# An RWKV-7 decoder layer on eight cores: earlier first loads, later clears, another order of the block ahead of the FFN, norm weights ahead of the root

## The chip, the cores and the metric

The kernel runs on all 8 cores of one Trainium2 chip (TRN2). Each core runs the same program on its own window of the tokens. The metric is the device time of the slowest core, in microseconds; a time of a kernel is the median over its runs.

## What is computed

One layer (DEPTH 1, so the mixer is RWKV-7 time mixing), model width 1024, 2048 tokens, 16 heads of 64, float32:

```
y   = rms_norm(x) * g0                       # then xx = shift(y) - y
k,v,r = (y + xx*mu) @ w_k, w_v, w_r          # each with its own mu
decay, a, g from low-rank products (LoRA) of the mixed y
for every token and head:                    # a recurrence over 2048 tokens
    S = S*decay + (S a) b^T + v k^T ;  out = S r
att = (group_norm(out)*ln_w + ln_b + bonus) * g
h   = x + rms_norm(att @ w_o) * g1
y2  = rms_norm(h) * g2
f   = (silu(causal_conv3(y2 @ w_gate)) * (y2 @ w_up)) @ w_out     # D_FF = 2816
out = h + rms_norm(f) * g3
```

## The kernel before

Core c gets a window of 2048 tokens that ends with its own 256 (zeros stand in front for the early cores). It computes keys, values and the recurrence over the whole window, and receptance, gate, w_o and the FFN only for its own tokens and two ahead of them. Matrix products are done as three products of a rounded ("high") part and the rest ("low"): `PASSES` = high x high, high x low, low x high. ScalarE makes the high part by a copy, VectorE or GpSimd the low part by a subtraction.

The engines' programs are written out by hand, one list per engine, tied by semaphores. Between stages stands a block border, which every engine must reach. The credited semaphores start at 64, which GpSimd adds one by one (`credit`, L195) in a block of its own.

1. **Constants** (`constants`, L204): ten small loads, TensorE turns them, VectorE copies them.
2. **Keys and values** (`project_keys_values`, L270): eight tiles of 256 tokens, then the values. SP loads x (L383), panels 0 to 3 of w_k (L392), the LoRA weights (L396), then panels 4 to 7, each when the high and low part of the panel four before is taken. The first tile: ScalarE squares x (L624), takes the root (L630), scales (L635) and makes the high panels (L649); TensorE transposes (L1037); VectorE takes y (L835), shifts (L851), blends (L857, `blend`), makes the low halves (L925, `low_first`) and the low panels 4 to 7 (L939); GpSimd makes low panels 0 to 3 (L539, `low_panel`), scales the LoRA weights (L548, L552) and makes the low part of w_a (L555). TensorE's key products (L1050) and head sums (L1061) follow. SP issues the second tile of x behind the w_a loads (L411, L412), which wait for the first late low panel.
3. **Own tokens** (`project_own`, L1141): receptance, gate and bonus; eight stores of rows (L1210) to memory, read again in stage 4 (L1629). SP waits for all of them at the end.
4. **Recurrence** (`recur`, L1367): 16 chunks of 128 tokens, two groups of heads half a period apart, in ticks written out in tables. Per chunk an inverse is built by doubling (b, m16, t, u, w, wT), then solved. Its buffers are cleared first: z and zc by GpSimd (L1535), att_b, att_k, u16, eps and centre by VectorE (L1769 to L1773), and each engine waits for all of it (`wait_set_up`). GpSimd's tT (L1544) and m_lo (L1550) stand on the way of the first inverse.
5. **w_o, FFN and output** (`finish_tokens`, L1968): three blocks of 128 tokens: TensorE `project(n)` (L2086) and `turn(n)` (L2096), ScalarE squares and roots (L2180, L2183, L2191, L2193), VectorE scales (L2261), adds (L2265), normalises (L2283), takes the turned block (L2287) and makes its low part (L2291). Then 22 FFN steps `into`/`outof` (L2117, L2123, L2134). At the end ScalarE squares, VectorE scales (L2329) and adds (L2334), SP stores (L2062).

## Time and profile before

| | us |
|---|---|
| median of 3 runs (1532.83, 1533.76, 1557.51) | 1533.76 |
| the profiled execution | 1530.7 |
| its span on the slowest core (core 1) | 1529.0 |
| spans of the eight cores | 1508.5 to 1529.0 |

| engine, core 1 | busy us | share |
|---|---|---|
| TensorE (PE) | 1336.4 | 87% |
| TensorE weight loads (PEld) | 1186.0 | 78% |
| VectorE (DVE) | 975.9 | 64% |
| ScalarE (ACT) | 795.5 | 52% |
| GpSimd (POOL) | 561.8 | 37% |

The stages of core 1 by their first TensorE work: keys from 48.0, values from 450.5, own tokens from 648.3, recurrence from 700.8, w_o from 1269.7, FFN from 1321.0, the last store issued at 1525.4. A line of the timeline has the start, the duration (from the first start to the last end where it merges several, "x8"), the engine, the line of the kernel, the operation and its tiles; brackets hold the idle time of the engine before it and who ended it. "PEclk" is the granted TensorE clock, 1.00 being 2.4 GHz and 0.50 being 1.2 GHz.

### The profile page before, as it was taken

The numbers are of one execution on the slowest core, as the hardware profiler recorded it, in microseconds if no ns is written. First come the engines' busy times: TensorE is split into PE (matmuls) and PEld (weight loads), VectorE is DVE, ScalarE is ACT, GpSimd is POOL, SyncE is SP. The second block draws the span as 40 slices with busy tenths as digits, with TensorE's granted clock in tenths as the row PEclk, the third lists the DMA queues.
The fourth block names the chain that finished last, engine by engine and source line by source line (L and its number), as shares of the span: only waits on it lengthen the run. The fifth ranks groups of instructions, "written<-read, shape, count | busy, mean of one in ns | idle before, by whom it ended". The sixth has DMA issues, their size and how long they took to land. (4 is left out here: it accounts for less than half of the span.)

```text
span 1529.0 us, 36577 instructions; the slowest of 8 cores (1508.5 to 1529.0 us)
## 1 busy us (share of the span) xinstructions
PE 1336.4 (87%) x15026; PEld 1186.0 (78%) x15026; DVE 975.9 (64%) x1502; ACT 795.5 (52%) x1436; POOL 561.8 (37%) x486
## 2 busy tenths in 40 slices
PE   1599899889989999894999999999989977699996
PEld 0588888778877788683898888889878746699885
DVE  3337866886799723164766767667666625667776
ACT  2346666666665322332666676666654424444443
POOL 3213313331465422643444354443533420134432
PEclk9999999999999999996999999999999978899998
DMA  4324532443456852286112222123211007166550
GB/s 126 96 56 108 117 91 92 118 113 93 135 158 192 209 158 96 71 264 216 58 58 86 69 75 85 58 85 107 78 57 43 29 28 222 58 186 184 165 165 28
DMA packets 151763, 169.52 MB, mean 111 GB/s; under 512 B 8798, under 2 KB 134958, under 8 KB 151598
## 3 DMA queue, kind: packets, MB, share of 16 engines
q1 hardware_dynamic: 151598, 167.18, 37.2%
q8 instruction: 121, 1.98, 0.5%
q14 instruction: 44, 0.36, 0.1%
HBM read 115.11 MB, written 52.04 MB: 109 GB/s over the span
## 5 line engine op out<-in xcount | busy, mean ns | idle before, releaser
L1544 POOL TENSOR_TENSOR tT<-att_b,masks_memory 128x1024 f16<-128x1024 f32 x32 | 75.9, 2371 | 258.0 <-DVE att_b L1742 258.0
L1703 DVE CAST_PREDICATED t<-masks_memory,bank_inv 128x512 f16<-128x512 uint32 x128 | 90.7, 709 | 117.7 <-PE bank_inv L1871 117.5
L1645 ACT ACTIVATE u<-bank_inv 128x512 f16<-128x512 f32 x192 | 114.7, 598 | 60.7 <-PE bank_inv L1852 50.2
L563 POOL TENSOR_TENSOR arena<-arena 128x256 f32<-128x256 f32 x64 | 51.9, 811 | 235.8 <-ACT arena L704 214.9
L2070 POOL TENSOR_TENSOR w_split<-w_raw,w_split 128x1024 fp32r<-128x1024 f32 x22 | 76.2, 3464 | 169.3 <-ACT w_split L2167 169.3
L1050 PE MATMUL pK<-mix_even,weights 128*128 128x256 f32 x768 | 117.3, 305 | 18.4 <-issue 18.4
L1050 PE MATMUL pK<-mix_odd,weights 128*128 128x256 f32 x768 | 121.3, 311 | 0.9 <-POOL mix_odd L572 0.9
L1050 PEld LDWEIGHTS pK<-mix_even,weights 128*128 128x128 f32 x768 | 105.0, 198 | 22.1 <-issue 18.7
L1050 PEld LDWEIGHTS pK<-mix_odd,weights 128*128 128x128 f32 x768 | 107.8, 202 | 5.3 <-POOL mix_odd L572 1.1
L1703 DVE CAST_PREDICATED tT<-masks_memory,bank_inv 128x512 f16<-128x512 uint32 x128 | 90.6, 708 | 8.2 <-PE bank_inv L1871 8.1
L857 DVE SCALAR_TENSOR_TENSOR mix_raw<-mix_raw,vec,y_both 128x256 f32<-128x256 f32 x128 | 87.6, 748 | 0.6
L1852 PE MATMUL bank_inv<-t,m 128*128 128x64 f16 x1280 | 65.2, 194 | 12.0 <-DVE t L1703 10.0
L2117 PEld LDWEIGHTS bank_f<-y_split,w_split 128*128 128x128 f32 x528 | 66.4, 192 | 11.2 <-DVE w_split L2241 7.0
L2117 PE MATMUL bank_f<-y_split,w_split 128*128 128x258 f32 x528 | 69.5, 288 | 4.9 <-DVE y_split L2291 3.1
L572 POOL TENSOR_TENSOR mix_odd<-mix_raw,mix_odd 128x1024 fp32r<-128x1024 f32 x16 | 43.7, 2732 | 81.3 <-ACT mix_odd L645 81.3
L1645 ACT ACTIVATE res<-bank_sol 128x512 bf16<-128x512 f32 x96 | 57.3, 597 | 25.4 <-PE bank_sol L1876 16.7
L662 ACT ACTIVATE keys_t<-pK 128x256 f32<-128x256 f32 x64 | 24.5, 383 | 86.9 <-PE pK L1050 86.8
L851 DVE TENSOR_TENSOR mix_raw<-y_both 128x2048 f32<-128x2048 f32 x16 | 38.4, 2400 | 47.6 <-POOL mix_even L572 28.5
L2134 PE MATMUL bank_f<-w_split,mix_odd 128*128 128x512 f32 x264 | 66.4, 401 | 2.5 <-DVE mix_odd L2297 2.5
L1550 POOL TENSOR_TENSOR m_lo<-att_b,m 128x1024 f16<-128x1024 f32 x32 | 68.2, 2132 | 0.0
L2241 DVE TENSOR_TENSOR w_split<-w_raw,w_split 128x2048 fp32r<-128x2048 f32 x22 | 50.4, 2292 | 27.7 <-ACT w_split L2163 27.7
L2123 PE MATMUL bank_f<-y_split,w_split 128*128 128x256 f32 x528 | 66.7, 282 | 0.0
(310 smaller groups left out, 3822.1 us busy)
## 6 DMA issues: line engine op xcount, KB each, us to landing
scratch_rows<-arena SPq DMA_DIRECT2D x64, 386.0 KB, 3.8
w_raw<-in_ffn_w_in_dram SPq DMA_DIRECT2D x44, 512.0 KB, 5.4
first_rows<-scratch_rows SPq DMA_DIRECT2D x16, 772.0 KB, 4.6
rows<-scratch_rows SPq DMA_DIRECT2D x16, 772.0 KB, 4.5
w_raw<-in_ffn_w_out_dram SPq DMA_DIRECT2D x22, 512.0 KB, 6.2
xb<-in_x_dram SPq DMA_DIRECT2D x8, 1024.0 KB, 10.2
y_normed<-y_both SPq DMA_DIRECT2D x8, 1024.0 KB, 10.0
y_both<-y_normed SPq DMA_DIRECT2D x7, 1028.0 KB, 8.9
```

Of the source, the lines that this page charges most:

```text
L563: G.tensor_tensor(out_rows[i][:, :, SA:SA + C], kk[i][:, :].rearrange("q (c t) -> q c t", t=C), ex[i][:, PRE, :, 0:C], ALU.mult).then_inc( ...
L857: last = V.scalar_tensor_tensor(out=raw[:, q, :], in0=raw[:, q, :], scalar=k.vec[:, mu + q:mu + q + 1], in1=yT[tile_of(tt)][:, q, 1:T + 1] ...
L1050: mm = T_.matmul(pK[p % 2][:, 0:T], wk[:, x, p, q, :], mix[tt % 2][:, y, q, :], start=(q == 0 and j == 0), stop=(q == KC - 1 and j == 2))
L1544: G.tensor_tensor(tT16[g][i % 2][:, :, :], att_b[g][:, :, :], start[:, :].unsqueeze(1).to_broadcast([P, GH, C]), ALU.mult).then_inc(tT_rea ...
L1550: G.tensor_tensor(m_lo[g][i % 2][:, :, :], att_b[g][:, :, :], m16[g][i % 2][:, :, :], ALU.subtract)\
L1645: nc.scalar.activation(out, in_, ACT.Copy, scale=scale).then_inc(took["act"][chain_of[name]][g], 1)
L1703: V.copy_predicated(halves_of_heads(table, m, part), halves(mask.bitcast(u32), m, part).unsqueeze(1).to_broadcast([P, GH, HC // m, m]), b. ...
L1852: mm = T.matmul(out[:, h, :], m16[g][i % 2][:, h, :], halves(t16[g][:, h, :], m, 0), start=True, stop=True)
L2070: nc.gpsimd.tensor_tensor(split(f % 2, LO, OUT), raw[slot(f)][:, OUT, :], split(f % 2, HI, OUT).bitcast(f32), ALU.subtract).then_inc(w_lo_ ...
L2117: mm = T_.matmul(pg[s][:, 0:TG], split(s, x, GATE)[:, q * P:(q + 1) * P], y2[:, y, q, WN - TG:WN], start=(q == 0 and j == 0), stop=(q == K ...
L2123: mm = T_.matmul(pu[s][:, 0:T], split(s, x, UP)[:, q * P:(q + 1) * P], y2[:, y, q, WN - T:WN], start=(q == 0 and j == 0), stop=(q == KC - ...
L2134: mm = T_.matmul(po[b][half][:, :], act2[s][:, x, b * P:(b + 1) * P], split(s, y, OUT)[:, half * 512:(half + 1) * 512], start=(f == 0 and ...
```

## The change

- **Constants.** The constants are filled from inside stage 2 (`fill_constants`). SP issues the first tile of x, panels 0 to 3 and the two LoRA weights in the same block, behind the ten small loads; GpSimd adds the stage's 52 credits there; ScalarE runs a root there on one column. The separate credit block is gone.
- **Low panels 0 to 3** are made by VectorE: panel 0 between the two blends, 1 to 3 behind the second low half.
- **Own rows.** The last store has a semaphore of its own, waited for by SP ahead of the loads of own rows in stage 4.
- **Recurrence.** GpSimd clears u16; VectorE clears att_b of group 0 first, the rest behind its first take; GpSimd clears z and zc behind its first m_lo. The waits stand at the first use.
- **w_o.** `turn(0)` and `turn(1)` stand inside `project(2)`; high and low parts of the first FFN weight come earlier (`high_in(0)` when `project(2)` has used two of eight parts of w_o); normalising, high and low parts go by halves; the FFN's first product waits for the first half.
- **Norm weights.** The product is multiplied by the weight (post1, post2) by half as soon as its squares are taken; the addition takes the root's scale with it.
- **Output** is stored by halves.

The diff (indentation shortened; declarations, passed arguments and the copies of unchanged lines left out):

```diff
+def fill_constants(nc, k, a, rows, spare, pv, credited, first_loads):
-rows = c.enter_context(nc.sbuf_tensor("vec_rows", [P, P], f32))
-pv = c.enter_context(nc.psum_tensor("pv", [P, P], f32))
...
+ def _(act):
+  act.wait_ge(built, 5)
+  nc.scalar.activation(spare, k.ones_head[:, 0:1], ACT.Sqrt)
...
+  for s in credited:
+   pool.sem_inc(s, CREDIT)
...
+def first_loads(sp):
+ sp.dma_start(xb[:, :, :], x_rows[0:TB, :, :].rearrange("n p d -> p n d")).then_inc(x_loaded, 16)
+ for p in range(4):
+  load_panel(sp, p)
+ for at, n, of in ((0, LW, "rwkv_w1"), (LW, LA, "rwkv_a1")):
+  sp.dma_start(lora_cur[:, :, at:at + n], a[of][0, :, :].rearrange("(c p) f -> p c f", p=P))\
+  .then_inc(lora_loaded, 16)
+def load_panel(sp, p):
+ sp.dma_start(panels[p % 4].rearrange("p (c f) -> p c f", f=P), wk_dram[:, :, p * P:(p + 1) * P])\
+ .then_inc(wk_loaded[p % 4], 16)
+fill_constants(nc, k, a, weights.arena[:, 0:P], weights.arena[:, P:P + 1], pS[:, 0:P], credited, first_loads)
...
-  load_x(0)
-  for p in range(KC):
-   if p >= 4:
-    sp.wait_ge(wk_hi, p - 3)
-    sp.wait_ge(wk_lo, p - 3)
-   sp.dma_start(panels[p % 4].rearrange("p (c f) -> p c f", f=P), wk_dram[:, :, p * P:(p + 1) * P])\
-   .then_inc(wk_loaded[p % 4], 16)
-   if p == 3:
-    for at, n, of in ((0, LW, "rwkv_w1"), (LW, LA, "rwkv_a1")):
-     sp.dma_start(lora_cur[:, :, at:at + n], a[of][0, :, :].rearrange("(c p) f -> p c f", p=P))\
-     .then_inc(lora_loaded, 16)
+  for p in range(4, KC):
+   sp.wait_ge(wk_hi, p - 3)
+   sp.wait_ge(wk_lo, p - 3)
+   load_panel(sp, p)
...
-  def low_panel(p):
-   pool.wait_ge(wk_hi, p + 1)
-   G.tensor_tensor(wk[:, LO, p, :, :].rearrange("p c f -> p (c f)"), panels[p % 4],
-       wk[:, HI, p, :, :].rearrange("p c f -> p (c f)").bitcast(f32), ALU.subtract)\
-   .then_inc(wk_lo, 1)
-  for p in range(4):
-   low_panel(p)
...
+  def low_panel(p):
+   dve.wait_ge(wk_hi, p + 1)
+   V.tensor_tensor(wk[:, LO, p, :, :].rearrange("p c f -> p (c f)"), panels[p % 4],
+       wk[:, HI, p, :, :].rearrange("p c f -> p (c f)").bitcast(f32), ALU.subtract)\
+   .then_inc(wk_lo, 1)
...
-  for half in range(2):
-   blend(0, half)
-  for half in range(2):
-   low_first(half)
+  blend(0, 0)
+  low_panel(0)
+  low_first(0)
+  blend(0, 1)
+  low_first(1)
+  for p in range(1, 4):
+   low_panel(p)
...
+   if p == KC - 1:
+    sp.wait_ge(rows_stored[p % ROW_SLOTS], CREDIT + 16 * (p // ROW_SLOTS))
+   stored = last_stored if p == KC - 1 else rows_stored[p % ROW_SLOTS]
-   .then_inc(rows_stored[p % ROW_SLOTS], 16)
+   .then_inc(stored, 16)
-   sp.wait_ge(rows_stored[i], CREDIT + 16 * len(range(i, KC, ROW_SLOTS)))
+   if i != (KC - 1) % ROW_SLOTS:
+    sp.wait_ge(rows_stored[i], CREDIT + 16 * len(range(i, KC, ROW_SLOTS)))
...
+def wait_zeros(eng):
+ eng.wait_ge(cleared_u, NG)
...
- eng.wait_ge(cleared, 3 * NG + 2)
+ eng.wait_ge(cleared, 2 * NG + 2)
...
-  for t in z + zc:
-   G.memset(t[:], 0.0).then_inc(cleared_state, 1)
-  wait_set_up(pool)
+  for t in u16:
+   G.memset(t[:], 0.0).then_inc(cleared_u, 1)
...
+    if i == 0 and g == 0:
+     for t in z + zc:
+      G.memset(t[:], 0.0).then_inc(cleared_state, 1)
...
+    sp.wait_ge(own_stored, 16)
...
+    wait_set_up(act)
...
-  wait_set_up(act)
+  wait_zeros(act)
...
+   if i == 1:
+    dve.wait_ge(cleared_state, 2 * NG)
...
+  def clear_att_b(g):
+   V.tensor_copy(att_b[g][:, :, :], k.ident[:, :].unsqueeze(1).to_broadcast([P, GH, C])).then_inc(cleared, 1)
+  def set_up_rest():
+   clear_att_b(1)
+   for t in att_k:
+    V.memset(t[:], 0.0).then_inc(cleared, 1)
+   V.memset(eps[:, :], GN_EPS).then_inc(cleared, 1)
+   V.scalar_tensor_tensor(out=centre[:, :], in0=k.ones_head[:, :], scalar=-1.0 / HD, in1=k.ident[:, :],
+        op0=ALU.mult, op1=ALU.add).then_inc(cleared, 1)
...
+    if name in ("b", "k") and i == 0:
+     dve.wait_ge(cleared, g + 1 if name == "b" else 2 * NG + 2)
...
+    if (name, i, g) == ("b", 0, 0):
+     set_up_rest()
...
+    if i == 0:
+     dve.wait_ge(cleared_state, 2 * NG)
...
-  for t in att_b:
-   V.tensor_copy(t[:, :, :], k.ident[:, :].unsqueeze(1).to_broadcast([P, GH, C])).then_inc(cleared, 1)
-  for t in att_k + u16:
-   V.memset(t[:], 0.0).then_inc(cleared, 1)
-  V.memset(eps[:, :], GN_EPS).then_inc(cleared, 1)
-  V.scalar_tensor_tensor(out=centre[:, :], in0=k.ones_head[:, :], scalar=-1.0 / HD, in1=k.ident[:, :],
-       op0=ALU.mult, op1=ALU.add).then_inc(cleared, 1)
-  wait_set_up(dve)
+  clear_att_b(0)
...
+    if i == 0:
+     wait_set_up(pe)
...
-   sp.wait_ge(out_ready, CREDIT + HALVES * (b + 1))
-   sp.dma_start(out_rows[b, :, :], h[OC - NB + b][:, :]).then_inc(stored, 16)
-  sp.wait_ge(stored, 16 * NB)
+   for half in range(HALVES):
+    cols = slice(half * 512, (half + 1) * 512)
+    sp.wait_ge(out_ready, CREDIT + HALVES * b + half + 1)
+    sp.dma_start(out_rows[b, :, cols], h[OC - NB + b][:, cols]).then_inc(stored, 16)
+  sp.wait_ge(stored, 16 * NB * HALVES)
...
+   pe.wait_ge(squared, CREDIT + HALVES * (n - 1))
...
+    if n == OC - 1 and q == 3:
+     turn(0)
+    if n == OC - 1 and q == KC - 1:
+     turn(1)
...
+    if n == OC - 1 and q == 1:
+     mm.then_inc(wo_used, 1)
...
-   pe.wait_ge(hn_ready, CREDIT + n + 1)
+    pe.wait_ge(hn_ready, CREDIT + 2 * n + i + 1)
...
-  turn(0)
-  turn(1)
...
+    if f == 0 and q == KC // 2:
+     pe.wait_ge(y2_lo, CREDIT + 2 * OC)
...
-  pe.wait_ge(y2_lo, CREDIT + OC)
+  pe.wait_ge(y2_lo, CREDIT + 2 * OC - 1)
...
+  pe.wait_ge(squared, CREDIT + HALVES * OC)
...
-   act.wait_ge(o_made, CREDIT + HALVES * OC)
+   if f == 0:
+    act.wait_ge(wo_used, 1)
+   else:
+    act.wait_ge(o_made, CREDIT + HALVES * OC)
...
+  def high_y2(n):
+   for i in range(2):
+    act.wait_ge(y2_made, CREDIT + 2 * n + i + 1)
+    nc.scalar.activation(y2[:, HI, 4 * i:4 * i + 4, n * P:(n + 1) * P], y2_raw[:, 4 * i:4 * i + 4, :],
+         ACT.Copy).then_inc(y2_hi, 1)
...
-   if n == OC - 1:
+   if n == 1:
...
-   if n == OC - 1:
-    high_out(0)
-    high_in(1)
-   act.wait_ge(y2_made, CREDIT + 2 * (n + 1))
-   nc.scalar.activation(y2[:, HI, :, n * P:(n + 1) * P], y2_raw[:, :, :], ACT.Copy).then_inc(y2_hi, 1)
+   if n == 1:
+    high_y2(0)
+    high_y2(1)
+  high_in(1)
+  high_y2(2)
+  high_out(0)
...
-  for n in range(OC):
-   if n == 0:
-    low_g(1)
+  def weigh(n, half):
+   cols = slice(half * 512, (half + 1) * 512)
+   dve.wait_ge(h_ready, CREDIT + n)
+   dve.wait_ge(squared, CREDIT + HALVES * n + half + 1)
+   V.tensor_tensor(scaled_o[:, cols], pO[n][half][:, :], post1[:, cols], ALU.mult).then_inc(scaled, 1)
+  def add_rows(n):
...
+   weigh(n, 1)
...
-   dve.wait_ge(h_ready, CREDIT + n)
-   for half in range(HALVES):
-    cols = slice(half * 512, (half + 1) * 512)
-    V.scalar_tensor_tensor(out=scaled_o[:, cols], in0=pO[n][half][:, :], scalar=rs[:, n:n + 1],
-         in1=post1[:, cols], op0=ALU.mult, op1=ALU.mult).then_inc(scaled, 1)
...
-   V.tensor_tensor(h[n][:, :], h[n][:, :], scaled_o[:, :], ALU.add).then_inc(h_ready, 1)
-   if n == 0:
-    low_g(2)
-   if n == 1:
-    dve.wait_ge(conv_turned, 1)
-    V.tensor_copy(conv_vec[:, :, :].rearrange("p w c -> p (w c)"), bank[6][:, 0:(TAPS + 1) * FC])\
-    .then_inc(conv_ready, 1)
-   if n == OC - 1:
-    low_w(0)
+   V.scalar_tensor_tensor(out=h[n][:, :], in0=scaled_o[:, :], scalar=rs[:, n:n + 1], in1=h[n][:, :],
+        op0=ALU.mult, op1=ALU.add).then_inc(h_ready, 1)
+  def normalise(n):
...
-   dve.wait_ge(t_made, CREDIT + 2 * n)
-   V.tensor_scalar(hn[:, :], h[n][:, :], rs2[:, n:n + 1], None, ALU.mult).then_inc(hn_ready, 1)
+   for i in range(2):
+    cols = slice(512 * i, 512 * (i + 1))
+    dve.wait_ge(t_made, CREDIT + 2 * (n - 1) + i + 1)
+    V.tensor_scalar(hn[:, cols], h[n][:, cols], rs2[:, n:n + 1], None, ALU.mult).then_inc(hn_ready, 1)
+  def turned(n):
...
-    dve.wait_ge(y2_lo, CREDIT + n)
+    dve.wait_ge(y2_lo, CREDIT + 2 * (n - 1) + i + 1)
...
-   dve.wait_ge(y2_hi, CREDIT + n + 1)
-   V.tensor_tensor(y2[:, LO, :, n * P:(n + 1) * P], y2_raw[:, :, :],
-       y2[:, HI, :, n * P:(n + 1) * P].bitcast(f32), ALU.subtract).then_inc(y2_lo, 1)
+  def low_y2(n):
+   for i in range(2):
+    dve.wait_ge(y2_hi, CREDIT + 2 * n + i + 1)
+    V.tensor_tensor(y2[:, LO, 4 * i:4 * i + 4, n * P:(n + 1) * P], y2_raw[:, 4 * i:4 * i + 4, :],
+        y2[:, HI, 4 * i:4 * i + 4, n * P:(n + 1) * P].bitcast(f32), ALU.subtract)\
+    .then_inc(y2_lo, 1)
+  low_g(1)
+  weigh(0, 0)
+  add_rows(0)
+  low_g(2)
+  normalise(0)
+  dve.wait_ge(conv_turned, 1)
+  V.tensor_copy(conv_vec[:, :, :].rearrange("p w c -> p (w c)"), bank[6][:, 0:(TAPS + 1) * FC])\
+  .then_inc(conv_ready, 1)
+  weigh(1, 0)
+  add_rows(1)
+  normalise(1)
+  turned(0)
+  low_w(0)
+  low_y2(0)
+  turned(1)
+  weigh(2, 0)
+  add_rows(2)
+  low_y2(1)
+  normalise(2)
+  turned(2)
+  low_y2(2)
...
+   def weigh_out(half):
+    cols = slice(half * 512, (half + 1) * 512)
+    dve.wait_ge(squared_f, CREDIT + HALVES * b + half + 1)
+    V.tensor_tensor(scaled_o[:, cols], po[b][half][:, :], post2[:, cols], ALU.mult).then_inc(scaled_f, 1)
+   dve.wait_ge(out_ready, CREDIT + HALVES * b)
+   weigh_out(0)
...
+   weigh_out(1)
...
-   dve.wait_ge(out_ready, CREDIT + HALVES * b)
-   for half in range(HALVES):
-    cols = slice(half * 512, (half + 1) * 512)
-    V.scalar_tensor_tensor(out=scaled_o[:, cols], in0=po[b][half][:, :], scalar=rf[:, b:b + 1],
-         in1=post2[:, cols], op0=ALU.mult, op1=ALU.mult).then_inc(scaled_f, 1)
...
-    V.tensor_tensor(h[OC - NB + b][:, cols], h[OC - NB + b][:, cols], scaled_o[:, cols], ALU.add)\
-    .then_inc(out_ready, 1)
+    V.scalar_tensor_tensor(out=h[OC - NB + b][:, cols], in0=scaled_o[:, cols], scalar=rf[:, b:b + 1],
+         in1=h[OC - NB + b][:, cols], op0=ALU.mult, op1=ALU.add).then_inc(out_ready, 1)
```

## Rows read from the trace of the kernel before

**Rows 1.** All cores: span, mean granted TensorE clock

```profile
core 1: 1529.0 us, clock 0.960
core 2: 1508.5 us, clock 0.969
```

**Rows 2.** Stretches: us, busy per engine, granted clock (PEclk), DMA share, GB/s

```profile
65.00:450.00 385.00, 351.77 (x2410) 317.62 (x2410) 276.08 (x513) 244.04 (x559) 123.43 (x175) 0.96 0.37 102
```

**Rows 3.** Timeline, SP queue's issues at the start: start, us, line, transfer

```profile
4.91 0.40 SPq L230 DMA_DIRECT2D vec_rows<-in_rwkv_mu_dram  x1
13.02 0.40 SPq L383 DMA_DIRECT2D xb<-in_x_dram  x1
25.00 1.90 SPq L396 DMA_DIRECT2D lora_cur<-in_rwkv_a_dram  x1
```

**Rows 4.** Timeline, ScalarE, first tile of x (idle before, releaser in brackets)

```profile
20.44 1.06 ACT L624 ACTIVATE spare<-xb 128x1024 bf16<-128x1024 f32 x1 [6.05 <-DMA xb<-in_x_dram]
22.79 1.28 ACT L630 ACT_TABLE_LOAD   x1
```

**Rows 5.** Timeline, VectorE, first tile: shift, blend, low halves

```profile
30.47 4.09 DVE L851 TENSOR_TENSOR mix_raw<-y_both 128x2048 f32<-128x2048 f32 x1
34.59 10.96 DVE L857 SCALAR_TENSOR_TENSOR mix_raw<-mix_raw,vec,y_both 128x256 f32<-128x256 f32 x8
45.47 2.42 DVE L925 TENSOR_TENSOR mix_even<-mix_raw,mix_even 128x1024 fp32r<-128x1024 f32 x2
```

**Rows 6.** Timeline, GpSimd in the same stretch

```profile
27.74 4.67 POOL L539 TENSOR_TENSOR weights<-keys_t,weights 128x1024 fp32r<-128x1024 f32 x2 [11.82 <-ACT weights L649]
32.37 6.87 POOL L539 TENSOR_TENSOR weights<-y_both,weights 128x1024 fp32r<-128x1024 f32 x2
41.68 2.40 POOL L552 TENSOR_TENSOR lora_cur<-lora_cur,lora_prev 128x1024 f32<-128x1024 f32 x1
```

**Rows 7.** DMA issues, first 70 us: transfer, count, KB each, us to landing

```profile
lora_cur<-in_rwkv_a_dram SPq DMA_DIRECT2D x1, 256.0 KB, 5.7
```

**Rows 8.** Timeline, VectorE, the same lines for the second tile

```profile
81.94 2.30 DVE L851 TENSOR_TENSOR mix_raw<-y_both 128x2048 f32<-128x2048 f32 x1
84.27 3.26 DVE L857 SCALAR_TENSOR_TENSOR mix_raw<-mix_raw,vec,y_both 128x256 f32<-128x256 f32 x8
```

**Rows 9.** Timeline, second tile of x, and the TensorE stall behind it

```profile
50.93 0.65 SPq L383 DMA_DIRECT2D xb<-in_x_dram  x1
61.34 1.06 ACT L624 ACTIVATE spare<-xb 128x1024 bf16<-128x1024 f32 x1 [3.00 <-DMA xb<-in_x_dram]
64.79 1.22 PE L1061 MATMUL pS<-arena,heads 128*128 128x256 f32 x2 [7.37 <-ACT arena L665]
```

**Rows 10.** Timeline, two stage borders (idle before in brackets)

```profile
689.03 2.23 SPq L1210 DMA_DIRECT2D own_rows<-weights_plain  x2
695.25 2.04 DVE L1769 COPY att_b<-ident 128x1024 f32<-128x1024 f32 x2 [4.38 <-PEq L2366]
1266.03 0.10 POOL L2067 MEMSET eps_c<- 128x1 f32 x1 [0.92 <-POOLq L2371]
```

**Rows 11.** Timeline, first TensorE work of the recurrence

```profile
700.78 2.08 PE L1795 MATMUL bank_inv<-first_rows 64*128 64x128 f32 x16 [11.88 <-DVE centre L1773]
```

**Rows 12.** Timeline, last block before the FFN

```profile
1310.01 1.41 DVE L2261 SCALAR_TENSOR_TENSOR scaled_o<-bank_f,rs,post_attention 128x512 f32<-128x512 f32 x2
1311.52 1.23 DVE L2265 TENSOR_TENSOR first_rows<-first_rows,scaled_o 128x1024 f32<-128x1024 f32 x1
1312.66 2.29 DVE L2241 TENSOR_TENSOR w_split<-w_raw,w_split 128x2048 fp32r<-128x2048 f32 x1
1315.06 0.75 DVE L2283 TENSOR_SCALAR gated<-first_rows,rs 128x1024 f32<-128x1024 f32 x1
1320.96 4.67 PE L2117 MATMUL bank_f<-y_split,w_split 128*128 128x258 f32 x24 [3.13 <-DVE y_split L2291]
```

**Rows 13.** Timeline, VectorE, the last block of output

```profile
1522.80 1.41 DVE L2329 SCALAR_TENSOR_TENSOR scaled_o<-bank_f,rs_f,post_ffn 128x512 f32<-128x512 f32 x2
```

More of the change, by code:

```diff
@@ L231, in _ @@
                              a["rwkv_mu"][0, :, :].rearrange("m (c p) -> (m c) p", p=P)).then_inc(rows_loaded, 16)
+                first_loads(sp)
+            @block.scalar
+            def _(act):
+                act.wait_ge(built, 5)
+                nc.scalar.activation(spare, k.ones_head[:, 0:1], ACT.Sqrt)
             @block.gpsimd
@@ L1138, in _, with project_own @@
                 all_slots(slot)
-def project_own(nc, k, a, weights, own, load_first, v_dram, own_rows):
+def project_own(nc, k, a, weights, own, load_first, last_stored, v_dram, own_rows):
     T = TO
@@ L1364, in __init__, with recur @@
             of_group(n) for n in ("yn_ready", "ya_ready", "gated_ready", "yg_ready"))
-def recur(nc, k, a, late, masks, rows_first, vals_first, signals, scratch, v_dram, own_rows, gated, later):
+def recur(nc, k, a, late, masks, rows_first, vals_first, signals, own_stored, scratch, v_dram, own_rows, gated, later):
     NG = 2
@@ L2360, in trunk @@
         out_stored = ctx.enter_context(nc.semaphore("out_stored"))
+        own_stored = ctx.enter_context(nc.semaphore("own_stored"))
         with ExitStack() as projections:
@@ L2371, in trunk @@
         with nc.cleanup_on_exit():
-            recur(nc, k, a, late, masks, rows_first, vals_first, recur_signals, scratch, v_dram, own_rows, gated, finish_signals.credited)
+            recur(nc, k, a, late, masks, rows_first, vals_first, recur_signals, own_stored, scratch, v_dram, own_rows, gated, finish_signals.credited)
         with nc.cleanup_on_exit():
```

10 lines of the change are left out of this document (4 added, 6 removed).

## The prediction

> **What bounds the kernel now.** I read the spans of the cores first. The measured time is that of the slowest core, core 1; the program is the same on each, and still core 2 ends 20.5 us earlier at a higher mean clock [rows 1]. Then the busy time by stretch: in the key projection TensorE works 351.8 of 385 us [rows 2], and the change doesn't touch the products there. What it touches are the places where TensorE waits: the start, the border ahead of the recurrence, the recurrence's set-up, the last block ahead of the FFN, and the output. Nothing in the program is tied to a point of time, so what is saved at such a place should reach the end, if no other wait grows.
>
> **Start, step by step.** Three things happen here.
>
> (a) The loads. The last small load of the constants is issued at 4.91, the first load of x at 13.02; two borders and the 52 credits lie between [rows 3]. After the change x is issued at about 5.4. But SP must issue all seven first loads before it reaches the border, and its issuing takes 13.02 to 26.90, 13.9 us, because the queue holds it back [rows 3]. So SP is free at 5.4 + 13.9 = 19.2; a border costs 0.92 [rows 10], so every engine starts at 20.2. ScalarE began on x at 20.44 [rows 4]. On core 1 the early load is worth only 0.2 us. The table load of 1.28 [rows 4] goes ahead of the border: 1.3.
>
> (b) The low halves of panels 0 to 3 move from GpSimd to VectorE. In the first tile VectorE's shift takes 4.09 and its eight blends 10.96 [rows 5]; in the second tile, with GpSimd quiet, 2.30 and 3.26 [rows 8]. GpSimd's pieces stretch in the same time, from 4.67 for two to 6.87 for two [rows 6]. The two engines take turns. The Trainium skill, page "SBUF — State Buffer", section "SBUF: two separate sides", says that a VectorE instruction with two SBUF inputs and a GpSimd instruction that reads SBUF exclude each other for the whole instruction; the trace agrees, since the shift loses 1.8 us, the rest of a GpSimd piece. By that rule a LoRA step still running would hold the new shift back by up to 2.4, and the sum below would be 12.6. What stays on GpSimd is the LoRA preparation, 2.4 for the last step and as much for the two before it [rows 6]. Its load lands 5.7 us after issue [rows 7], so at 25.0 - 7.7 + 5.7 = 23.0, and it runs to 27.8. The shift would start at about 30.5 - 1.5 = 29.0, behind it. VectorE's way from shift to the last low half was 30.47 to 47.89 [rows 5], 17.4 us. It becomes 2.30 + 1.63 + 1.2 (panel 0) + 1.2 (low half) + 1.63 + 1.2 (ScalarE's high half) + 1.2 = 10.4, at 1.2 a piece [rows 5] and 0.41 a blend [rows 8]. So 7.1 are saved, and the first product starts 8.6 us earlier.
>
> (c) What is late next. TensorE then stalls 7.37 us until 64.79, because ScalarE stands in order behind the second tile of x, issued at 50.93 and landed at 61.34 [rows 9]. That was 3.0 after the low halves were done. SP issues it behind panels 5 to 7, the first late low panel and the wa2 loads. In the new order three low panels (3.6 us) come ahead of that on VectorE, so it leaves at 39.3 + 6.8 = 46.1, 4.8 earlier instead of 8.6. Panels 6 and 7 are now still in flight: I take 1 us off. **Term: 3.8.** Bounds: if panels 5 to 7 cost x their whole time (1.5 MB, about 6 us by the pace of [rows 3]: 3.5 MB in 13.9), it is -1; if the landing is also less crowded than the 10.4 us of [rows 9], up to 7.
>
> **Border ahead of the recurrence.** SP no longer waits for the last of the eight row stores. The last two were issued within 2.23 us, and work begins at 695.25 [rows 10]; less 0.92, the last one landed at 694.3, 3.4 after its issue. The one before it left 1.9 earlier. **Term: 1.8,** bounds 0 (that one lands last) and 1.9.
>
> **Recurrence set-up.** TensorE starts at 700.78, behind VectorE's clears, which began at 695.25 [rows 10, 11]. Now it needs none for the first attention product: 5.5 us. VectorE's one clear ahead of its first take lasts 1.0 and hides under the product's 2.08 [rows 11]. The clears that move behind that take compete with GpSimd's first product, which is on the chain. By [rows 6] such a meeting costs GpSimd up to 2.2 (6.87 against 4.67); one copy of 1.0 [rows 10] stands first in its way, so I take 1.0, the middle between nothing and 2.2. The 2.6 us of GpSimd's clears move behind its second product, where VectorE and TensorE have other work. **Term: 4.5,** bounds 3.3 and 5.5.
>
> **Before the FFN.** The turn of block 0 and the turn of block 1 move inside the third w_o product: the same TensorE work, in another order, free. The last block is a chain: two scalings 1.41, an addition 1.23, behind them VectorE's 2.29 for the first FFN weight, which holds the next reciprocal for some 0.6, normalising 0.75, turning, high and low halves, and the FFN's first product at 1320.96 [rows 12]. After: the first half is weighted beside the second square and the second half beside the root, so of 1.41 + 0.1 only 0.6 stays ahead of the addition: 0.9. The 2.29 are done earlier, while TensorE still works on the third product: 0.6. From normalising (1315.06) to the product (1320.96) there are 5.9 us of normalising, turning, taking, high and low parts, one behind the other; by halves, with the FFN starting on the first one, the way is half of each link and a fixed part, which I put at 3.9 (bounds 2.95, the bare half, and 5.2): 2.0. ScalarE's high part of the second FFN weight now stands ahead of the last high halves; it fits beside normalising and turning. **Term: 3.5,** bounds 2 and 4.5.
>
> **Output.** The two blocks stand in a row on VectorE. In each the scaling of 1.41 [rows 13] leaves the way behind the root, and weighting of 0.7 a half comes in ahead of it: the first block's beside the squares and the root's table load, the second block's one half (0.7) behind the first block's end, the other beside its root. That is 1.41 + 1.41 - 0.7 - 0.7 at least; the last store, now half a block, can only end earlier. **Term: 1.4,** bounds 1 and 1.8.
>
> **Sum:** 3.8 + 1.8 + 4.5 + 3.5 + 1.4 = 15.0 (bounds 5.3 and 20.7). The profiled execution took 1530.7 for its span of 1529.0: it would take 1515.7. It lies 3.1 under the median of the runs, 1533.8, so I forecast **1518.8**. What a measurement of this kernel can tell from no change is about 2%, 31 us; the forecast is 1.0%.
>
> **Rivals.**
> - *The border holds the start.* The early loads would not do what they are for: if SP leaves its queue only when the last load has landed, everything starts at 23.0 + 0.9 = 24.0, 3.8 later than I assume. Then the start term is 0 and the time 1522.6. For it: SP's issues really are held back for 13.9 us [rows 3]. Against: it issued the last load 5.7 us before that landed [rows 7].
> - *The cores' phases improve.* Core 2 shows that the same program can run 20.5 us shorter [rows 1]. If the slowest core also loses some of its stalls (on the early cores the x load is not the bound in the start), half of that comes on top: 25 us, 1508.8; all of it would be 35.5 us, 1498.3.
> - *The cores' phases get worse; slower than before.* In the key projection TensorE stands 33 us in 385 [rows 2], with rows being stored by eight cores at once; cores that now leave the start several us apart meet in the memory in another pattern. If the slowest core stalls a further 20.5 us, the whole spread of [rows 1], the time is 1518.8 + 20.5 = 1539.3. It decides from 15 us of additional stalls. Against: the slowest core has most of these stalls already.
>
> **Numbers.** Forecast 0.58 (10 to 20 us saved), held start 0.15, better phases 0.15 (a third of it beyond 2%), worse phases 0.12 (a sixth of it beyond 2%). Faster by over 2%: 0.05; slower by over 2%: 0.02; within: 0.93. The range takes the bounds of the sum, 1513 to 1528.5, and some us for the phases on both sides: 1508 to 1531; outside lie most of the worse phases and a part of the better ones.
>
> **What would show it.** Right: ScalarE's first work at about 20 on core 1, shift at 2.3 and blends at 0.41, first key product at 39 to 40, the stall before the first sums still there and ending at about 61; recurrence's first product at the border, 7 us earlier against the row before it; FFN's first product 3.5 us closer to the end of the third w_o product. Wrong: a first work after 23 (border), a second x load that lands no earlier than at 60, a first GpSimd product in the recurrence of over 4.5 us, or stalls in 65 to 450 that differ from before by more than 5 us.

## The result, and the profile after

The changed kernel takes 1519.05 us (median of 5 runs, 1517.06 to 1556.49) against 1533.76 (median of 5, 1532.83 to 1564.81). The ratio is 0.9901, 95% interval 0.9879 to 0.9924: 1% faster, under the 2% that one comparison can tell. The forecast was 1518.8 in 1508 to 1531. In some executions the cores of one die or of both show a lower granted clock and take longer; every ratio below, and from the experiments on every time and mean too, leaves them out. The profiled execution took 1517.06; its slowest core is now core 7, where it was core 1 [rows 1]. Core 7, like core 1, is one of the four odd cores, which come later through the start: their first head sums are at 60.7 to 61.8, those of the even cores at 54.5 to 56.6. Three of the spans:

```profile
core 1: 1506.5 us, clock 0.965
core 2: 1495.6 us, clock 0.970
...
core 7: 1515.3 us, clock 0.958
```

A median of slowest cores says little about terms of 1 to 5 us. So I cut the program at eight products that TensorE makes on every core, and took the mean over the eight cores of each piece. "Head sums" are the first products of L1078 (L1061 before), in front of which TensorE stalls. The second column of "after" is another profiled execution of the same kernel (c1 below); what differs between these two is noise. The piece from the first head sums to the first value product is called the key stretch below.

| mean of 8 cores, us | before | after | after, again |
|---|---|---|---|
| start to first key product | 46.4 | 37.3 | 37.6 |
| to first head sums | 15.5 | 21.0 | 20.9 |
| to first value product | 378.2 | 376.5 | 381.5 |
| to own tokens | 199.1 | 199.9 | 199.1 |
| to first recurrence product | 53.4 | 46.0 | 46.8 |
| to first w_o product | 567.7 | 570.4 | 569.2 |
| to first FFN product | 51.6 | 47.1 | 47.0 |
| to last FFN group | 197.8 | 197.1 | 197.2 |
| to the end | 10.1 | 8.9 | 8.7 |
| mean span | 1519.9 | 1504.3 | 1508.0 |

**The start**, by the timeline of core 7 (columns: start, duration, engine, line, operation, and in brackets the engine's idle time and what ended it):

```profile
6.95 8.64 SPq L382 DMA_DIRECT2D y_both<-in_rwkv_w_rkv_dram  x2
...
17.36 1.98 SPq L378 DMA_DIRECT2D lora_cur<-in_rwkv_a_dram  x1
...
19.81 1.06 ACT L632 ACTIVATE spare<-xb 128x1024 bf16<-128x1024 f32 x1 [17.51 <-PEq L222]
...
25.32 2.38 POOL L560 TENSOR_TENSOR lora_cur<-lora_cur,lora_prev 128x1024 f32<-128x1024 f32 x1
...
29.05 2.29 DVE L859 TENSOR_TENSOR mix_raw<-y_both 128x2048 f32<-128x2048 f32 x1
...
31.38 1.67 DVE L865 SCALAR_TENSOR_TENSOR mix_raw<-mix_raw,vec,y_both 128x256 f32<-128x256 f32 x4
...
39.43 5.46 PE L1067 MATMUL pK<-mix_even,weights 128*128 128x256 f32 x24 [11.20 <-issue]
...
46.04 1.07 SPq L407 DMA_DIRECT2D xb<-in_x_dram  x1
...
57.23 1.06 ACT L632 ACTIVATE spare<-xb 128x1024 bf16<-128x1024 f32 x1 [4.09 <-DMA xb<-in_x_dram]
...
60.69 1.22 PE L1078 MATMUL pS<-arena,heads 128*128 128x256 f32 x2 [10.70 <-ACT arena L673]
```

SP issues until 19.34, and ScalarE's first square comes 0.5 later, only 0.6 earlier than before [rows 4], though x leaves at 5.36. The shift is at 2.29 instead of 4.09 [rows 5]. The first key product comes 8.6 us earlier than on core 1 before (9.0 in the mean of the cores), and TensorE stands 10.70 us ahead of the head sums instead of 7.37 [rows 9]. So of the 9.0 the head sums keep 3.5.

**The border and the recurrence's set-up**:

```profile
686.17 2.13 SPq L1230 DMA_DIRECT2D own_rows<-weights_plain  x2
...
690.53 1.46 DVE L1755 COPY att_b<-ident 128x1024 f32<-128x1024 f32 x1 [2.62 <-PEq L2456]
690.53 2.08 PE L1835 MATMUL bank_inv<-first_rows 64*128 64x128 f32 x16 [4.49 <-PEq L2456]
...
693.83 0.68 DVE L1755 COPY att_b<-ident 128x1024 f32<-128x1024 f32 x1
...
694.02 2.70 POOL L1567 TENSOR_TENSOR tT<-att_b,masks_memory 128x1024 f16<-128x1024 f32 x1 [1.14 <-DVE att_b L1785]
...
696.86 1.01 PE L1881 MATMUL bank_inv<-masks_memory,tT 128*128 128x128 f16 x8 [4.25 <-POOL tT L1567]
```

The same two instructions in the kernel before, on core 1 (GpSimd's first product of the recurrence, and the TensorE work that it releases):

```profile
704.55 2.34 POOL L1544 TENSOR_TENSOR tT<-att_b,masks_memory 128x1024 f16<-128x1024 f32 x1 [6.76 <-DVE att_b L1742]
...
707.04 1.01 PE L1839 MATMUL bank_inv<-masks_memory,tT 128*128 128x128 f16 x8 [4.18 <-POOL tT L1544]
```

From the end of the last stores' issue (688.30) to the first work are 2.2 us; before they were 4.0 [rows 10]. And TensorE's first product starts with that work instead of 5.5 behind it [rows 11].

**Ahead of the FFN, and the output**:

```profile
1299.64 0.58 ACT L2240 ACTIVATE squares<-bank_f 128x512 bf16<-128x512 f32 x1
...
1300.42 0.69 DVE L2315 TENSOR_TENSOR scaled_o<-bank_f,post_attention 128x512 f32<-128x512 f32 x1 [1.34 <-ACT squares L2240]
...
1301.91 1.28 DVE L2326 SCALAR_TENSOR_TENSOR first_rows<-scaled_o,rs,first_rows 128x1024 f32<-128x1024 f32 x1
...
1304.93 0.88 DVE L2341 TENSOR_SCALAR gated<-first_rows,rs 128x512 f32<-128x512 f32 x2
...
1308.83 5.53 PE L2167 MATMUL bank_f<-y_split,w_split 128*128 128x258 f32 x24 [1.38 <-DVE y_split L2354]
...
1505.43 0.69 DVE L2410 TENSOR_TENSOR scaled_o<-bank_f,post_ffn 128x512 f32<-128x512 f32 x1 [1.84 <-ACT squares L2284]
...
1507.95 1.42 DVE L2423 SCALAR_TENSOR_TENSOR first_rows<-scaled_o,rs_f,first_rows 128x512 f32<-128x512 f32 x2
```

Between VectorE's normalising and the FFN's first product lie 3.9 us, where it was 5.9 [rows 12].

### The profile page after: what moved, and what is told of

Same layout as the page of the kernel before. It is cut to its first block and busy times, and to the rows that moved or that the text cites. A ratio compares the mean times of both kernels' runs of the same rounds, so it can differ in the third digit from the quotient of the medians.

```text
span 1515.3 us, 36597 instructions; the slowest of 8 cores (1495.6 to 1515.3 us)
## 1 busy us (share of the span) xinstructions
PE 1336.9 (88%) x15026; PEld 1185.9 (78%) x15026; DVE 971.4 (64%) x1510; ACT 795.2 (52%) x1439; POOL 551.5 (36%) x484
## 5 line engine op out<-in xcount | busy, mean ns | idle before, releaser
L865 DVE SCALAR_TENSOR_TENSOR mix_raw<-mix_raw,vec,y_both 128x256 f32<-128x256 f32 x128 | 80.1, 690 | 0.6
L1894 PE MATMUL bank_inv<-t,m 128*128 128x64 f16 x1280 | 65.0, 193 | 12.1 <-DVE t L1731 10.1
## 6 DMA issues: line engine op xcount, KB each, us to landing
y_normed<-y_both SPq DMA_DIRECT2D x8, 1024.0 KB, 12.3
```

The costliest lines, as they stand in the source:

```text
L865: last = V.scalar_tensor_tensor(out=raw[:, q, :], in0=raw[:, q, :], scalar=k.vec[:, mu + q:mu + q + 1], in1=yT[tile_of(tt)][:, q, 1:T + 1] ...
L1894: mm = T.matmul(out[:, h, :], m16[g][i % 2][:, h, :], halves(t16[g][:, h, :], m, 0), start=True, stop=True)
```

## The experiments

Two batches of four and one of two. Every batch had its own runs of the kernel before (medians 1536.5, 1535.6 and 1533.0), so times are best read by their ratios. Each kernel has one profiled execution, but the spans of all cores are known for every run. From these comes a second measure: the mean span of the eight cores, over the runs that count, and how far it lies below that of the kernel before in the same batch (± is one standard error).

| | runs | mean span | below the kernel before |
|---|---|---|---|
| c1 | 5 | 1508.5 | 15.6 ± 0.8 |
| e1 | 4 | 1511.8 | 12.3 ± 0.7 |
| e2 | 8 | 1512.2 | 12.0 ± 0.8 |
| e3 | 8 | 1512.1 | 12.0 ± 0.6 |
| e4 | 8 | 1510.1 | 13.5 ± 1.0 |
| e5 | 3 | 1501.3 | 22.3 ± 1.7 |
| e6 | 4 | 1499.7 | 23.9 ± 1.6 |
| e7 | 3 | 1494.9 | 28.6 ± 0.8 |
| e8 | 4 | 1501.9 | 21.4 ± 1.5 |
| e9 | 4 | 1491.9 | 31.5 ± 2.4 |

### c1, e1, e2, e3: the change again, and one part taken back at a time

c1 is the changed kernel itself. e1 takes back everything in the start: the first loads and the table load go behind the border, the low panels back to GpSimd:

```diff
-        fill_constants(nc, k, a, ..., credited, first_loads)
+        credit(nc, credited)                        # the constants are filled in a block of their own
...
+                for p in range(4):
+                    low_panel(p)                    # GpSimd
...
-                for p in range(1, 4):
-                    low_panel(p)                    # VectorE
```

e2 takes back the recurrence's set-up (the last store's later wait stays):

```diff
-                for t in u16:
-                    G.memset(t[:], 0.0).then_inc(cleared_u, 1)
+                for t in z + zc:
+                    G.memset(t[:], 0.0).then_inc(cleared_state, 1)
+                wait_set_up(pool)
...
+                wait_set_up(pe)
                 all_steps(do)
```

e3 takes back the order ahead of the FFN (turns, halves, weighting ahead of the root); the output stays changed:

```diff
-                        if n == OC - 1 and q == 3:
-                            turn(0)
-                        if n == OC - 1 and q == KC - 1:
-                            turn(1)
...
+                turn(0)
                 project(2)
+                turn(1)
                 turn(2)
```

Expected of c1:

> The changed kernel once more, to see how far the stages of its eight cores repeat. If the sum of local terms is the cause (theory), the first head sums come at 54 to 62 us on every core again, 46.0 us lie between the first work of the own tokens and the first of the recurrence (mean of the cores, 53.4 before), and 47.1 between the first w_o product and the first FFN product (51.6 before); the ratio to the kernel before is 0.990. If the cores' phases made the gain (rival), these three repeat but the long stages differ by 5 us or more in the mean of the cores, and the ratio leaves 0.988 to 0.992. The recurrence took 567.7 us from its first product to w_o's before and 570.4 after (means): if that is chance, it comes out nearer to 568 here.

Of e1:

> The changed kernel with the start of the kernel before: constants and credits in blocks of their own, first loads behind them, low panels 0 to 3 on GpSimd. Theory: it takes back the start term alone, 3.5 us in the mean of the first head sums (58.4 to 61.9), and the total is 3 to 4 us above the changed kernel. Rival (phases): the slowest core's place in the long key stage depends on how far apart the cores leave the start, and the total moves by under 1 or over 7 us.

Of e2:

> The changed kernel with the recurrence's clears as before, all ahead of its first product; the last row store stays unwaited. Theory: the way from the own tokens to the recurrence grows from 46.0 to 51.5 us (5.5), the recurrence itself stays at 570 and the total is 5.5 above the changed kernel. Rival (given back): the changed set-up makes the recurrence 2.7 us longer, so here it is back at 567.7, and the total is only 2.8 above.

Of e3:

> The changed kernel with the block ahead of the FFN as before (order of turns, whole-block normalising, scaling by the root first); the output's end keeps its new form. Theory: the way from w_o's first product to the FFN's grows from 47.1 to 51.6 us, the total by 4.5, and the FFN itself stays. Forecast term was 3.5. Rival: half of the gain is the shorter first FFN steps, then the FFN stage grows by 0.7 too, in all 5.2.

| | time, us | ratio to before | mean span, profiled execution | the piece taken back |
|---|---|---|---|---|
| c1 | 1518.90 | 0.9905 [0.9875, 0.9935] | 1508.0 | |
| e1 | 1524.18 | 0.9929 [0.9899, 0.9959] | 1512.9 | head sums at 62.4 instead of 58.4 |
| e2 | 1522.98 | 0.9912 [0.9881, 0.9942] | 1510.5 | way to the recurrence 52.4 instead of 46.4 |
| e3 | 1525.09 | 0.9929 [0.9908, 0.9949] | 1513.6 | w_o to FFN 51.6 instead of 47.05 |

By the time of the slowest core these intervals overlap and none of the three parts is shown. The mean spans show each one: taking back the start costs 3.3 us, the set-up 3.6 and the order 3.6, each with an error of about 1. The pieces show where: undoing a part moves its own piece back to what it was before the change, and the others, the key stretch aside, stay within 1.6 us. The one exception is the recurrence: from its first product to w_o it takes 567.7 and 566.6 us with the old set-up (before and e2), and 569.2 to 572.1 in the eight profiled executions with the new one (after, c1, e1, e3 to e7; mean 570.7). So of the 6.4 us that the shorter way to the recurrence brings (52.85 to 46.4 in the means of the same executions), 3.6 are given back inside it, as e2's rival had it. e8 below asks where.

Of c1's expectations the three local pieces repeat within 0.8 us, and so does the ratio. The recurrence is at 569.2, not nearer to 568. The key stretch differs by 5.0 us between "after" and c1, which I had named as a sign of the rival of the phases; but neither execution has a key stretch clearly shorter than before, so it does not make the gain.

### e4: the low panels alone back on GpSimd

```diff
+                for p in range(4):
+                    low_panel(p)                    # GpSimd, ahead of the LoRA weights
...
-                low_panel(0)                        # VectorE
...
-                for p in range(1, 4):
-                    low_panel(p)
```

> The changed kernel with one thing put back: the low halves of weight panels 0 to 3 are taken by GpSimd again, ahead of its scaling of the LoRA weights. Means over the cores of the two profiled executions of the changed kernel: first key product at 37.5 us, first head sums at 58.4 us. Theory (step b of the prediction: GpSimd's four subtractions and VectorE's shift and blends hold each other up): the shift is back at 4 us and the blends are above 2 us each instead of 1.67, the first key product comes at 44 to 46 us, the head sums 2 to 4 us later than 58.4, and the time is 2 to 4 us above the changed kernel's. Rival (the 9 us came from the earlier start alone, and where the subtractions run does not matter): first key product within 1.5 us of 37.5, head sums within 1 us of 58.4, same time.

First key product 45.9 us, head sums 61.7, time 1519.96 (ratio 0.9903 [0.9875, 0.9930]). VectorE on core 7:

```profile
29.54 4.08 DVE L868 TENSOR_TENSOR mix_raw<-y_both 128x2048 f32<-128x2048 f32 x1
...
33.65 7.29 DVE L874 SCALAR_TENSOR_TENSOR mix_raw<-mix_raw,vec,y_both 128x256 f32<-128x256 f32 x4
```

The shift takes 4.08 again and four blends 7.29 instead of 1.67 (1.8 each, not quite the 2 that I had expected). So the early loads alone (this kernel) bring next to nothing: the first product comes at 45.9, before the change it came at 46.4. With the loads early, moving the subtractions brings the other 8.4 us, step (b). What the move brings without the early loads wasn't run. The time itself does not tell e4 from the changed kernel; the theory's 2 to 4 us are seen in the head sums (3.3 later), and the mean spans agree (2.1 ± 1.3).

### e5, e6, e7: what the changed start still waits for

e5 lets only x and two panels go ahead of the border, e6 sends the second x ahead of panels 4 to 7, e7 does both:

```diff
e5:              sp.dma_start(xb[:, :, :], x_rows[0:TB, :, :]...)
-            for p in range(4):
+            for p in range(2):
                 load_panel(sp, p)
...
+        def rest_of_first_loads(sp):                # first thing behind the border
             ...                                     # the two LoRA loads
+            for p in range(2, 4):
+                load_panel(sp, p)
e6:
+                sp.wait_ge(set_up, 3)
+                sp.dma_start(y_dram[:, :, 0:1], zero[:, :, :], ...).then_inc(y_stored, 16)
+                load_x(1)
                 for p in range(4, KC):
```

> The changed kernel, but only x(0) and weight panels 0 and 1 are issued ahead of the border; panels 2 and 3 and the two LoRA loads are issued first thing behind it. Theory (step a: SP's own issuing up to 19.3 us holds the border): ScalarE's first square starts at 12.5 to 14 us instead of 19.8, the first key product 4 to 6.5 us earlier than 37.5 (31 to 33.5), head sums 3 to 6 us earlier than 58.4, the time 3 to 6 us below the changed kernel's. Rival (the transfers themselves and not their issuing set the pace: x and the panels share the DMA engines with what follows): the first square may be early but the first key product stays within 1.5 us of 37.5, and the head sums within 1.5 us of 58.4.

> The changed kernel with the load of x(1) (and the small store of zeros ahead of it) issued ahead of weight panels 4 to 7 instead of behind them. Theory (step c: the stall in front of the first head sums is the late load of x(1)): x(1) leaves SP near 34 us instead of 46, ScalarE squares it at about 53 us, right behind its last rounding, instead of 57.2, and the head sums come 3 to 4 us earlier (54.5 to 55.5 in the mean), the time by as much lower. Rival (panels 4 to 7 are then late by what x(1) takes, and ScalarE waits for them instead): the head sums move by less than 1.5 us.

> Both of the last two edits together on the changed kernel: x(0), panels 0 and 1 ahead of the border, then panels 2 and 3 and the LoRA loads, then x(1), then panels 4 to 7. Theory: the two gains add up, since one moves the start of the chain and the other the wait at its end: head sums at 49 to 53 us in the mean, time 6 to 9 us below the changed kernel's. Rival: the panels' own rate becomes the bound and the pair brings no more than the better of the two alone (within 1.5 us).

| | first key product | head sums | mean span, profiled execution | time | ratio to before |
|---|---|---|---|---|---|
| after, c1 | 37.5 | 58.4 | 1504.3, 1508.0 | 1518.88, 1518.90 | 0.9901, 0.9905 |
| e5 | 32.3 | 54.0 | 1503.3 | 1513.67 | 0.9871 [0.9833, 0.9908] |
| e6 | 37.2 | 54.1 | 1496.6 | 1508.27 | 0.9837 [0.9809, 0.9865] |
| e7 | 32.4 | 49.4 | 1494.6 | 1505.58 | 0.9829 [0.9783, 0.9876] |

Both theories hold: the head sums come 4.4 and 4.3 us earlier, and 9.0 together. In e5 ScalarE waits for the landing of x and no longer for the border:

```profile
12.90 1.06 ACT L637 ACTIVATE spare<-xb 128x1024 bf16<-128x1024 f32 x1 [10.60 <-DMA xb<-in_x_dram]
```

In e6 the second x left SP at 27.55, earlier than the 34 that I had put down, since it waits only for the turns of the first tile; ScalarE squares it right behind its last rounding:

```profile
27.55 0.37 SPq L407 DMA_DIRECT2D xb<-in_x_dram  x1
...
52.45 1.04 ACT L632 ACTIVATE spare<-xb 128x1024 bf16<-128x1024 f32 x1
```

e7 also shows step (b)'s mechanism a second time, by accident. The LoRA weights now land late, and GpSimd's last step on them meets the shift:

```profile
21.73 2.35 POOL L565 TENSOR_TENSOR lora_cur<-lora_cur,lora_prev 128x1024 f32<-128x1024 f32 x1
...
21.95 4.28 DVE L864 TENSOR_TENSOR mix_raw<-y_both 128x2048 f32<-128x2048 f32 x1
```

GpSimd ends at 24.08. A shift of 2.29 that started only then would end at 26.37; it ended at 26.23. The Trainium skill, page "SBUF — State Buffer", section "SBUF: two separate sides", says that a VectorE instruction with two SBUF inputs and a GpSimd instruction that reads SBUF exclude each other for the whole instruction; the trace agrees within 0.14 us. In the changed kernel the two do not meet: GpSimd's last step ends at 27.70 and the shift starts at 29.05.

By their ratio e6 and e7 are the fastest kernels of the study. e6's interval lies below c1's [0.9875, 0.9935]; e7's touches it. What they gain is more than their share of the start: against c1 the mean spans fall by 8.3 and 13.0 us, the head sums by 4.3 and 9.0. The rest lies in the key stretch behind. The three kernels that load the second x early (e6, e7 and e9 below) take 373.2, 375.2 and 375.8 us there. The eight other profiled executions with changed code (after, c1, e1 to e5, e8) take 376.5 to 381.6. In both batches that have the two kinds, those with the early load are the shorter ones. So about 4 us more seem to go with the early load. By which wait isn't shown.

### e8, e9: the granted clock

Two pieces vary between executions of one kernel. One is the key stretch, 376.5 and 381.5 us for the same code. Over 88 cores of the eleven profiled executions from "after" to e9 it takes 368.8 to 386.7 us, and goes with the time that the granted clock took away (length times one less the granted clock, 5.3 to 15.7 us): length = 363.4 + 1.48 for each such us, correlation 0.89. The slope is over 1. Of the 1.48, TensorE's busy time takes 0.81 and its idle time 0.68. So where the clock is lower TensorE also waits longer, and the fit doesn't tell which comes first: longer waits can lengthen the stretch by themselves and bring the clock down as well. No run here separates the two in the key stretch. One of these dips on core 7 of the changed kernel, by windows (length, busy time and count of PE, PEld, DVE, ACT and POOL, then the granted clock, DMA share and GB/s):

```profile
225.00:235.00 10.00, 7.96 (x61) 7.29 (x59) 10.00 (x14) 5.70 (x13) 8.43 (x8) 1.00 0.55 167
235.00:239.00 4.00, 2.85 (x13) 2.47 (x14) 3.63 (x10) 4.00 (x12) 1.06 (x3) 0.67 0.48 177
```

The second window's clock of 0.67 is a mean over a part at full and a part at half. It follows two waits of TensorE at a border of tiles:

```profile
230.32 0.67 PE L1086 MATMUL pNorm<-spare,heads 128*128 128x256 f32 x2 [1.32 <-DVE arena L897]
...
236.15 0.38 PE L1111 MATMUL pZw<-hidden,wa 64*128 64x256 f32 x1 [1.87 <-ACT arena L688]
```

The other piece is the end of the recurrence. From GpSimd's last start of an inverse to the first w_o product the cores take 77.0 to 85.9 us, in clusters near 77, 81.5 and 84.5, and the granted clock says which: at full until the last 10 us, down twice with a pause between, or down for most of the last 30 us. With the old set-up (before, e2) the mean of 16 cores is 82.0, four of them at 77; with the new one (eight executions) it is 84.4 over 64 cores, one of them at 77. That is 2.4 of the 3.6 us given back.

e8 is the changed kernel and keeps TensorE at work there: products that nobody reads, ahead of each step of the last solve.

```diff
+                def fill(n):
+                    for _ in range(n):
+                        T.matmul(banks[0][INV][:, 0, :], ident16[:, :], m16[0][...][:, 0:4, :], start=True, stop=True)
                 def do(name, i, g):
+                    if warm[0]:                     # from the last z0 on
+                        fill({"rb": 4, "rk": 4, "centred": 3, "var": 4}.get(name, 3))
```

e9 is e7 with these, 24 more behind them, 12 ahead of `project(0)` and 28 ahead of `turn(2)`.

> The changed kernel plus matmuls whose result nobody reads, three or four products of 512 columns ahead of each step of the recurrence's last solve (chunk 7, second group), where TensorE otherwise waits 0.4 to 1.5 us for ScalarE or VectorE. Theory (the 77, 81 or 84 us from the last start of an inverse to the first w_o product depend on where in this stretch the granted clock falls to half, and not on the change): with TensorE kept at work the clock stays at full to the last step, the stretch takes 77 to 79 us on every core instead of 80.9 to 85.8, and the recurrence (first recurrence product to first w_o product) 562 to 566 us in the mean instead of 569 to 570; the time is 4 to 7 us below the changed kernel's. Rival (the stretch is longer in the changed kernel because of its moved clears and waits): the extra products change nothing or cost 1 to 4 us, and the stretch stays at 81 us or more on most cores.

> The kernel with both edits of the start (few loads first, x(1) early; mean span 1494.6 us), the same extra products in the last solve, 24 more behind it, 12 of 128 columns ahead of the first w_o product and 28 ahead of the last turn of h. Their results are not read. Theory (TensorE's waits of 10.6 us at that border and 6.7 us ahead of the last turn let the clock fall, and the first 5 us of w_o and of the feed-forward part then run at half clock): the stretch from the first w_o product to the first product of the feed-forward part falls from 47 to 43 to 45 us, and with the recurrence's 5 to 7 us the mean span comes to 1485 to 1489 us. Rival (extra products stand in the way of late ones, and the clock is not theirs to hold): mean span within 3 us of 1494.6, or above.

Core 7, where the last inverse starts at 1176.6 in the changed kernel and at 1177.1 in e8. The changed kernel, then e8:

```profile
1220.00:1240.00 20.00, 12.79 (x144) 9.48 (x142) 7.08 (x6) 4.43 (x8) 5.01 (x6) 0.74 0.16 53
1240.00:1260.00 20.00, 8.39 (x32) 3.74 (x28) 4.88 (x4) 4.97 (x7) 4.56 (x7) 0.50 0.09 18
```

```profile
1220.00:1240.00 20.00, 19.28 (x202) 11.24 (x201) 7.12 (x6) 4.60 (x8) 4.87 (x6) 1.00 0.16 53
1240.00:1260.00 20.00, 10.26 (x42) 5.67 (x39) 9.75 (x8) 9.84 (x12) 4.69 (x7) 0.79 0.30 90
```

The stretch takes 79.0 or 79.1 us on all eight cores, and the recurrence 564.4 instead of 569.2 to 570.4: the spread of this stretch goes with the clock and ends with it. The time is 1511.71 (1509.73 to 1515.15), ratio 0.9853 [0.9803, 0.9904], and the mean span lies 5.8 below c1's, each measured against its own batch. The rival is out as far as it says that the moved clears and waits themselves fill the time: they are still there. Whether they are what lets the clock fall earlier is not shown.

In e9 the clock stays at full over the border, and the first w_o products run at it. The changed kernel, then e9 (half as many products in one row):

```profile
1248.27 2.07 PE L1875 MATMUL bank_sol<-yn,ones_head 128*128 128x512 f32 x2 [1.26 <-ACT yn L1693]
...
1260.99 24.92 PE L2134 MATMUL bank_f<-w_split,g_split 128*128 128x512 f32 x96 [10.64 <-DVE w_split L2308]
```

```profile
1227.48 6.64 PE L1848 MATMUL bank_inv<-m,masks_memory 128*128 128x512 f16 x30
...
1235.04 2.92 PE L2168 MATMUL bank_f<-ones_head,ident 128*128 128x128 f32 x24 [0.93 <-PEq L2483]
...
1238.68 11.17 PE L2150 MATMUL bank_f<-w_split,g_split 128*128 128x512 f32 x48 [0.72 <-DVE w_split L2330]
```

In the profiled execution the piece from w_o to the FFN falls to 44.8, the mean span to 1486.3 and the slowest core to 1495.4 (1503.8 in e7): as forecast. It took 1497.14, the lowest time of the study. The other runs don't repeat it. Over the four that count the mean span is 1491.9 (1486.3 to 1495.3), 3.0 below e7's 1494.9 with an error of 2. That is under the forecast 5.6 to 9.6 and within the rival's 3. In each of the other three, two cores were granted only 0.955 to 0.962 of the clock and took 11 to 30 us more than the same cores in the profiled execution. The time is 1510.48, the ratio 0.9854 [0.9775, 0.9933]: not shown to be better than e7. So the added products do what they should to the clock of the stretch in the trace, but a gain of e9 over e7 isn't shown, nor whether the products have a part in the lower clock of those cores.

The same products at the tile borders of the key stretch and in the recurrence's first steps weren't tried. They would tell waits and clock apart there.

## Why the prediction was right, and where it missed

- **(a) The border holds the start.** Forecast 20.2 for the first work, measured 19.81. e5 shows the cause: with less to issue it is 12.90. The rival of a border that waits for the last landing (24.0) is out. The early loads bring almost nothing as placed (46.4 to 45.9 in e4), as (a) has it for core 1 and e4 shows for all cores.
- **(b) Low panels off GpSimd.** Forecast: shift at 29.0, first product at 39.4. Measured: 29.05 and 39.43; e4 undoes it. The meeting of the shift with a late LoRA step, which would have left a sum of 12.6, did not come about here; in e7 it did, and the shift took 4.28.
- **(c) The second x is late next.** Forecast: it leaves at 46.1, sums at 64.79 - 3.8 = 61.0. Measured: 46.04 and 60.69; in the mean of the cores 3.5 of 3.8 (61.9 to 58.4). By its own parts (39.3, then the 3.0 of before, then 3.6 for the three panels) the load would leave at 45.9; the 6.8 in the text is 0.2 more than they give. e6 shows that the load was the cause.
- **Border and set-up.** Forecast 1.8 and 5.5 on the way to the first product; by the rows 1.8 and 5.5, in the mean of the cores 7.0 together in the pair of executions and 6.4 over all of them. e2, which undoes the set-up alone, has 52.4 on that way: in the mean about 5.9 for the set-up and 1.0 for the store, which wasn't tested by itself. Then a step failed: the deduction of 1.0 for the set-up, put down to GpSimd's first product meeting VectorE's clears. That product took 2.70 instead of 2.34, and TensorE's next product stands 6.33 behind the first, 6.26 before: 0.1 us, not 1.0. What the recurrence gives back is 3.6 us, 2.4 of it in its last stretch, where the clock falls earlier, and 1.2 ahead of that. The clock's part in it was not in the forecast at all. So the two terms come to 2.8 instead of 6.3.
- **Before the FFN.** Forecast 3.5; measured 4.55 (e3 takes back the same), and 0.65 more inside the FFN. The mechanism was right, the term too small: 5.2 in all, over its upper bound of 4.5. e3's rival had it so.
- **Output.** Forecast 1.4, measured 1.3 in the pair (10.1 to 8.8); not tested by itself, and the last piece varies by some tenths (8.4 to 9.0 in the other kernels, 7.9 once).
- **The sum.** 3.5 + 2.8 + 4.55 + 0.65 + 1.3 = 12.8 against 15.0 forecast. The mean spans of the two executions fell by 15.6 and 11.9, and these two differ mostly in the key stretch (376.5 and 381.5); over all runs of c1's batch the fall is 15.6 ± 0.8. So some 3 us of the gain are in none of the pieces. The kernel before has one profiled execution only, and its mean span of 1519.9 is at the low end of that kernel's runs (1519.8 to 1527.8 in c1's batch), so its pieces may be short. The time came out within 0.3 us of the forecast. That is partly luck: one term 3.5 too large and one 1.7 too small, some 3 us that no term accounts for, and a stretch that varies by 5 us from execution to execution.
- **The phase rivals.** I put the spread of the cores down to traffic in memory. In the last stretch of the recurrence the runs show the granted clock as the cause: eight cores agree to 0.1 us once it is kept up. In the key stretch the length goes with the clock, but waits and clock aren't told apart, and whether traffic makes the waits is open.

Open: why the clock falls earlier with the new set-up, on more cores (the 16 cores with the old one are few, and e8 wasn't run with the old one); and why the key stretch is shorter with the second x early.

## What to carry to other kernels

In this kernel an engine whose queue still had loads to issue held the border up like one that computes: every engine started behind SP's last issue (19.34). So put ahead of a border only the loads that are needed first, and read the end of their issue in the trace. When a part is shortened, read which load was next in order and send it earlier; here that brought 4.3 us at the head sums, more than the 3.5 of the whole change to the start. Before a difference of some us is explained by the code, look at the granted clock of the stretch. And average over the cores, by pieces of the span and over all runs: undoing one part then shows where the time of the slowest core can't tell it. One profiled execution is one draw: e9's lay 5.6 us under the mean of its own runs.
